# Wide products for every down unit, and 14 low parts per layer made by ACT and an accumulating transfer

## What was changed

All 128 down units are paired. In groups 7 to 20, in the last unit of each four, DVE no longer makes the low part. ACT writes the negated raw weights, scaled by -1 and rounded as the high part is, into the low buffer, and GpSimd issues a transfer that adds the raw weights to it (raw + (-high) = low). SyncE may load the raw buffer anew only when that transfer has landed, and TensorE waits for it before the products with the low part.

```diff
-PAIRED = ((0, 7, 4), (7, 14, 2), (14, 21, 0), (21, 32, 4))
+PAIRED = ((0, 32, 4),)
...
+MOVED_GROUPS, MOVED_COLUMN = range(7, 21), 3
+
+
+def moved(n):
+
+    return n // GROUP in MOVED_GROUPS and n % GROUP == MOVED_COLUMN
+
+
+def moved_until(n):
+
+    return sum(moved(m) for m in range(n))
...
+        def moves(layer, n):
+
+            return 16 * (layer * moved_until(NK) + moved_until(n + 1))
...
+                def load_behind_moved(c, i):
+
+                    n = u["down"] + c
+                    slot = raw[n % RAW]
+                    if c == MOVED_COLUMN:
+                        sp.wait_ge(hi_done, i * GROUP + (n - RAW + 1))
+                        sp.wait_ge(low_moved, i * 16 + 16 * (layer * moved_until(NK) - MOVED_GROUPS.start))
+                    else:
+                        at = u["down"] + GROUP * MOVED_GROUPS.start + c
+                        sp.wait_ge(lo_done, i * (GROUP - 1) + (lows(at) - (GROUP - 1) * (MOVED_GROUPS.start + 1)))
+                    sp.dma_start(slot[:, :], downs(i, c)).then_inc(landed[n % RAW], 16)
...
                         if k % 2 == 0:
-                            pool.wait_ge(used, unit0[layer]["query"] + PACE_FROM[m] + k // 2)
+                            at = PACE_FROM[m] + k // 2
+                            pool.wait_ge(used, unit0[layer]["query"] + at)
+                            n = at - QUERY_UNITS + 2
+                            if moved(n):
+                                pool.wait_ge(low_begun, moves(layer, n) // 16)
+                                pool.dma_start(w_lo[(unit0[layer]["down"] + n) % SPLIT][:, :].bitcast(F32),
+                                               raw[(unit0[layer]["down"] + n) % RAW][:, :], accum_op=ALU.add
+                                               ).then_inc(low_moved, 16)
...
+                def begin_low(n):
+
+                    s = u["down"] + n
+                    act.wait_ge(landed[s % RAW], 16 * (s // RAW + 1))
+                    act.wait_ge(used, s - SPLIT + 1)
+                    act.activation(w_lo[s % SPLIT][:, :], raw[s % RAW][:, :], ACT.Copy, scale=-1.0).then_inc(low_begun, 1)
+
                 searched = SLOTS_FROM + SLOT * (ITEMS - FIRST_ITEMS + 1)
                 for n in range(searched):
                     split_hi(u["down"] + n + AHEAD)
+                    if moved(n + AHEAD + 1):
+                        begin_low(n + AHEAD + 1)
...
-                    split_lo_halves(u["down"] + n + AHEAD)
+                    if not moved(n + AHEAD):
+                        split_lo_halves(u["down"] + n + AHEAD)
...
+            def low_ready(n, i=0):
+
+                for layer, e in enumerate(unit0):
+                    if e["down"] <= n < e["up"] and moved(n - e["down"]):
+                        pe.wait_ge(hi_done, n + 1)
+                        pe.wait_ge(low_moved, moves(layer, n - e["down"]))
+                        return
+                pe.wait_ge(lo_done, i * GROUP + lows(n))
```

More of the change, by code:

```diff
@@ L248, in build @@
         lo_done = sem("lo_done")
+        low_begun = sem("low_begun")
+        low_moved = sem("low_moved")
         used = sem("used")
@@ L329, in build, with lows @@
         l0 = [dict(mix=0, up=MIX_OPERANDS), dict(mix=MIX_OPERANDS + NK, up=MIX_OPERANDS + NK + FT)]
+        def lows(n):
+            return n + 1 - sum(moved(g - e["down"]) for e in unit0 for g in range(e["down"], e["up"]) if g <= n)
+        def moves(layer, n):
+            return 16 * (layer * moved_until(NK) + moved_until(n + 1))
         block = ctx.enter_context(nc.Block())
@@ L338, in load @@
                 if not (isinstance(i, int) and n < RAW):
-                    sp.wait_ge(lo_done, i * GROUP + (n - RAW + 1))
+                    sp.wait_ge(lo_done, i * GROUP + lows(n - RAW))
                 sp.dma_start(raw[n % RAW][:, :], source).then_inc(landed[n % RAW], 16)
@@ L368, in _ @@
                 stream(u["query"], QUERY_UNITS, queries, 1)
-                stream(u["down"], NK, rows(down_units[layer]))
+                downs = rows(down_units[layer])
+                def load_behind_moved(c, i):
[8 more added lines that the diff above has]
+                    sp.dma_start(slot[:, :], downs(i, c)).then_inc(landed[n % RAW], 16)
+                with sp.Fori(0, MOVED_GROUPS.start + 1) as i:
+                    for c in range(GROUP):
+                        load(u["down"] + c, downs(i, c), i)
+                with sp.Fori(MOVED_GROUPS.start + 1, MOVED_GROUPS.stop + 1) as i:
+                    for c in range(GROUP):
+                        load_behind_moved(c, i)
+                with sp.Fori(MOVED_GROUPS.stop + 1, NK // GROUP) as i:
+                    for c in range(GROUP):
+                        n = u["down"] + c
+                        sp.wait_ge(lo_done, i * GROUP + (lows(n + GROUP * MOVED_GROUPS.stop) - GROUP * (MOVED_GROUPS.stop + 1)))
+                        sp.dma_start(raw[n % RAW][:, :], downs(i, c)).then_inc(landed[n % RAW], 16)
                 def up_weights(c, i):
@@ L1325, in low_first @@
                         sum_of(n - 1)
-                    split_lo_half(u["down"] + n + AHEAD, 0)
+                    if not moved(n + AHEAD):
+                        split_lo_half(u["down"] + n + AHEAD, 0)
                 def low_second(n):
-                    split_lo_half(u["down"] + n + AHEAD, 1)
+                    if not moved(n + AHEAD):
+                        split_lo_half(u["down"] + n + AHEAD, 1)
                 low(0)
@@ L1493, in three @@
                 return pe.matmul(out_ap, lo_s, hi_m, start=False, stop=stop)
+            def low_ready(n, i=0):
[5 more added lines that the diff above has]
+                pe.wait_ge(lo_done, i * GROUP + lows(n))
             def transposed(n, bank, read, i=0, group=GROUP, norm=None, amid=None):
                 s = n % SPLIT
-                pe.wait_ge(lo_done, i * group + (n + 1))
+                low_ready(n, i)
                 if read is not None:
@@ L1518, in pairs @@
                               start=k == 0, stop=False)
-                pe.wait_ge(lo_done, i * GROUP + (n + 1))
+                low_ready(n, i)
                 for k in range(KD):
@@ L1679, in v_columns @@
                                 s = (u["mix"] + 4 * c + n) % SPLIT
-                                pe.wait_ge(lo_done, i * 8 + (u["mix"] + 4 * c + n + 1))
+                                pe.wait_ge(lo_done, i * 8 + lows(u["mix"] + 4 * c + n))
                                 for kk in range(2):
@@ L1776, in _ @@
                 for c in range(GROUP):
-                    pe.wait_ge(lo_done, u["up"] + c + 1)
+                    low_ready(u["up"] + c)
                     pe.wait_ge(l_lo_first, GROUP * layer + c + 1)
```

## What the kernel has to compute

```python
def peer(h, w_query, sub_keys, expert_down, expert_up):
    ...
    q = (x @ w_query).reshape(T, PEER_HEADS, 2, D_HALF)
    s = jnp.einsum('thcd,hckd->thck', q, sub_keys).astype(jnp.float32)
    s1, i1 = lax.top_k(s[:, :, 0], PEER_TOPK)
    s2, i2 = lax.top_k(s[:, :, 1], PEER_TOPK)
    ...
    gate = jax.nn.softmax(top_s, axis=-1).astype(h.dtype)
    ...
        a = jax.nn.gelu(jnp.einsum('cd,chkd->chk', xc, expert_down[ic]))
        return jnp.einsum('chk,chkd->cd', a * gc, expert_up[ic])
```

## Baseline

| | before |
|---|---|
| time, median of 3 runs | 1925.58 us (1925.45 to 1926.43) |
| profiled execution, span from first to last instruction | 1870.0 us |
| profiled execution, its own time | not recorded |
| TensorE busy | 1844.9 us, 99% |
| DVE busy | 1464.1 us, 78% |
| ACT busy | 1005.2 us, 54% |
| GpSimd busy | 633.0 us, 34% |
| mean granted TensorE clock | 0.999 |

### Its profile

The page is one execution under the profiler, slowest core; times in us unless marked ns, Lnnn a source line. Parts: engine busy times, 40 slices in busy tenths (PEclk is TensorE's granted clock), DMA queues, the critical chain, the costliest instruction groups (busy, mean ns, idle before and its releaser), DMA issues.

```text
span 1870.0 us, 35652 instructions
## 1 busy us (share of the span) xinstructions
PE 1844.9 (99%) x10528; PEld 1613.3 (86%) x10528; DVE 1464.1 (78%) x3510; ACT 1005.2 (54%) x1678; POOL 633.0 (34%) x626
## 2 busy tenths in 40 slices
PE   7999999999999999999999999999999999999998
PEld 6878899998888888888899988899998888888887
DVE  5879999998677766667577789999998676667676
ACT  5655554455465565555444455554455455655554
POOL 1405777778710000000102104777777710000000
PEclk9999999999999999999999999999999999999999
DMA  7985666666678778986859845666666678777775
GB/s 232 344 296 172 190 189 183 186 180 198 192 244 242 241 242 281 289 304 198 303 163 327 287 164 163 192 192 182 184 185 190 193 231 248 240 241 241 242 242 186
DMA packets 159646, 420.65 MB, mean 225 GB/s; under 512 B 32443, under 2 KB 66267, under 8 KB 159036
## 3 DMA queue, kind: packets, MB, share of 16 engines
q1 hardware_dynamic: 130844, 371.32, 64.4%
q0 software_dynamic: 28704, 48.07, 7.6%
HBM read 382.30 MB, written 37.00 MB: 224 GB/s over the span
## 4 chain that ended last, share of the span: by engine, by line
PE 94%; DVE 3%; DMA 2%; ACT 1%; issue 1%; SPq 0%; POOL 0%; DVEq 0%; POOLq 0%; ACTq 0%
PE psum L1491 21%; PE psum L1493 21%; PE psum L1492 21%; PE psum L1517 19%; PE psum L1521 10%; PE psum L1739 1%; DVE w_lo L831 1%; DMA raw<-in_query 1%; PE psum L1706 1%; DMA g_t<-gates 1%; DVE big L905 0%; DMA raw<-in_attn_units 0%; PE psum L1607 0%; PE psum L1596 0%; PE psum L1628 0%
## 5 line engine op out<-in xcount | busy, mean ns | idle before, releaser
L519 ACT CAST w_hi<-raw 128x1024 fp32r<-128x1024 f32 x636 | 669.1, 1053 | 308.5 <-PE psum L1493 284.1
L453 POOL DMA_INDIRECT gates<-whole,address x512 | 558.3, 1090 | 251.3 <-issue 157.1
L1491 PE MATMUL psum<-w_hi,l_hi 128*128 128x512 f32 x1152 | 452.6, 393 | 1.7 <-DVE l_lo L1416 0.7
L1493 PE MATMUL psum<-w_hi,l_lo 128*128 128x512 f32 x1152 | 449.1, 390 | 0.0
L1492 PE MATMUL psum<-w_lo,l_hi 128*128 128x512 f32 x1152 | 448.8, 390 | 0.0
L831 DVE TENSOR_TENSOR w_lo<-raw,w_hi 128x1024 fp32r<-128x1024 f32 x348 | 421.9, 1219 | 30.9 <-ACT w_hi L519 30.9
L1517 PE MATMUL psum<-x_both,w_hi 128*128 128x512 f32 x1616 | 407.5, 394 | 0.0
L1517 PEld LDWEIGHTS psum<-x_both,w_hi 128*128 128x128 f32 x1616 | 290.5, 189 | 51.9
L742 ACT COPY big<-psum 128x256 f32<-128x256 f32 x256 | 95.3, 372 | 352.3 <-PE psum L1521 229.8
L847 DVE TENSOR_TENSOR w_lo<-raw,w_hi 128x512 fp32r<-128x512 f32 x392 | 266.7, 684 | 22.2 <-ACT w_hi L519 19.3
L1491 PE MATMUL psum<-x_both,w_hi 128*128 128x256 f32 x960 | 274.7, 286 | 6.4 <-DVE x_both L893 4.5
(11 more groups left out here) (156 smaller groups left out, 1591.2 us busy)
## 6 DMA issues: line engine op xcount, KB each, us to landing
raw<-in_down SPq DMA_DIRECT2D x256, 512.0 KB
raw<-in_up SPq DMA_DIRECT2D x256, 512.0 KB
raw<-in_sg_units SPq DMA_DIRECT2D x72, 512.0 KB
gates<-zeros POOLq DMA_DIRECT2D x64, 512.0 KB, 7.1
g_t<-gates SPq DMA_DIRECT2D x248, 128.0 KB, 4.3
raw<-in_query SPq DMA_DIRECT2D x32, 512.0 KB
raw<-in_attn_units SPq DMA_DIRECT2D x20, 512.0 KB
gates<-whole,address POOLq DMA_INDIRECT x512
```

Of the source, the lines that this page charges most:

```text
L453: pool.indirect_dma_start(flat, bass.IndirectOffsetOnAxis(address[:, TOPK * m + k:TOPK * m + k + 1], 0), whole[:, t, head, k:k + 1], None, ...
L519: act.copy(w_hi[n % SPLIT][:, :], raw[n % RAW][:, :]).then_inc(hi_done, 1)
L1491: pe.matmul(out_ap, hi_s, hi_m, start=start, stop=False)
L1493: return pe.matmul(out_ap, lo_s, hi_m, start=False, stop=stop)
```

## Expected

TensorE, taken as never idle in the down stages, sets the end: 84 units at 0.087 us save 7.3 us, giving 1918.3 us; some transfer waits make 1920 us likeliest, between 1917 and 1954 us in 8 cases of 10.

## On the chip

Change in run time: +0.51%.

The kernel after took 1933.47 us (median of 5 runs, 1924.29 to 1937.2) against 1925.45 us before (5 runs, 1922.58 to 1926.43). The ratio is 1.0051, with a 95% interval of 1.0034 to 1.0068: 8 us slower, where 5 us faster was forecast as the likeliest case. The profiled execution of the kernel after took 1924.29 us, the fastest of its five, so its trace shows less of the loss than most executions have.

The account below looks back on a forecast made before the run.

Parts of the forecast that it names:

- the likeliest case: Whole kernel: most transfers just make it, with some waits, 1920 us; chance of faster by over 0.2%: 0.44.
- The pairing removes 84 x 0.087 = 7.3 us from TensorE: Down stages: 84 units go from 2.88 to 2.79 us on a never idle TensorE, giving 1918.3 us.
- DVE stays just inside its budget: Down stages: each newly paired unit adds about 0.4 us to DVE, each moved unit removes about 1.3 us; nearly even.
- ACT has room for the negation of one unit in four: Down stages: ACT, busy 22 of 44 us, can take the negation of one unit in four.
- A transfer has 7.4 us, and most just make it: Moved units: 2 x 2.79 + 1.84 = 7.4 us from issue to need; similar 512 KB transfers took 7.1 and 7.4 us.
- GpSimd has 1.38 us per scatter, two per unit, so it can be late as well: Down stages: GpSimd, which issues the transfers, also has two scatters per unit, about 1.38 us each, and can be late.
- The transfers land 1 us late in all 28 moved units, about 1946 us: Moved units: strongest slower case, TensorE waits 28 us, about 1946 us; chance of slower overall 0.41.

## Afterwards

### Why the prediction was wrong

The main cause of the 8 us is that the 14 low parts per layer which go by a transfer, one in each of 14 neighbouring groups, come round too slowly: in the kernel after TensorE waited for them in 22 of 28 moved units, 31.0 us in all. With a moved unit in every second group only, the whole kernel took 1920.6 us beside a before of 1923.97 us (ratio 0.9982, interval 0.9964 to 0.9999), where the kernel after stood at 1933.47 us beside 1925.45 us (1.0051, 1.0034 to 1.0068). With all units paired and no low part moved it took 1920.06 us.

Two chains are each longer than the 11.17 us that TensorE needs for four paired units. The first is a closed loop through the raw buffer. There are four raw buffers and one moved unit in four, so every moved unit of a stretch lies in the same buffer: load, negation by ACT, issue, accumulating transfer, and only then the next load, 12.4 us in the round shown. The second is GpSimd's queue: one transfer and eight scatters of gates took it 11.6 to 13.2 us in the rounds in which it waited for nobody, and its delay is also a term of the loop. The loop is shown by itself. With every second scatter left out GpSimd waits for ACT instead, and the change still costs 17.0 us (1871.90 to 1888.94 us), with rounds of 12.2 us; with every second group moved in that kernel, 22 waits of 19.1 us become 5 of 3.0 us. Which of the two sets the round in the whole kernel is not shown: moving every second group relieves both. But the loop is enough for the size of the loss. Beside the pairing alone, moving 14 low parts per layer cost 11.4 us where GpSimd had half of its scatters (1877.51 to 1888.94 us), and an estimated 12 us where it had all (from the ratios 0.9988 and 1.0051 to the kernel before, both on some 1924 us).

Point by point:

- *The pairing removes 84 x 0.087 = 7.3 us from TensorE.* The unit times were right: in the kernel before with every second scatter left out, 28 paired units took 78.2 us and 28 unpaired ones 80.6 us. But the sum took for granted that nothing else would become late, and that TensorE is never idle before. The first trace shows that; the timed executions do not. A second trace of the unchanged kernel had a span of 1924.8 us instead of 1870.0 us. In the whole kernel the pairing alone took 1920.06 us against 1923.17 us, ratio 0.9988, which is not clear of no gain at all (0.9974 to 1.0002).

- *DVE stays just inside its budget.* DVE was not what TensorE waited for in the kernel after, so this is about right, and it was the right thing to look at: with every second scatter of gates left out, which nearly halves GpSimd's work and takes the late signals away, pairing with every low part on DVE cost 5.6 us (1871.90 to 1877.51 us), because DVE was busy 79.58 of 80 us. Moving 7 low parts per layer took 4.7 us of that back (1872.76 us). Moving 14 cost 11.4 us more than moving none (1888.94 us).

- *ACT has room for the negation of one unit in four.* Right in busy time, but the negation sits in the loop: ACT waited for the load 20 times, 25.1 us.

- *A transfer has 7.4 us, and most just make it.* This is the step that failed. The time was counted back from TensorE to the pace of GpSimd's issue, for one transfer by itself, as if the negated weights and a free GpSimd were always there at that moment. The estimate of 7.1 to 7.4 us for the transfer was near enough: where TensorE waited, it was 4.8 to 7.3 us from the issue to the low part in the kernel after, and 5.5 to 7.7 us with half of the scatters. What was left out is what starts each round. SyncE now waits for the transfer before it loads the same buffer, so a round is 3.5 us to the next negation, 1.1 us of negation, the delay of GpSimd and the transfer. In the round shown the transfer was issued at 287.78 and TensorE was ready at 291.91: it had 4.1 us instead of 7.4, and took 5.1. The loop stood in the change itself; its 3.5 us were measured only afterwards, but with 1.1 and 7.4 us less than 2.7 us were left for the load.

- *GpSimd has 1.38 us per scatter, two per unit, so it can be late as well.* True, and it needed a sum: eight scatters at 1.38 us are 11.0 us, and one transfer with its gap, 1.27 us in the trace after, makes 12.3 us for units that take 11.17 us. That is what was seen, 11.6 to 13.2 us. It is not the whole cause, as the change still cost 17.0 us with half of the scatters left out. How large its part is stays open: no run of the whole kernel takes the loop away and leaves GpSimd as full as it was.

- *The transfers land 1 us late in all 28 moved units, about 1946 us.* This was the forecast's case for a slower kernel, and it is close to what was seen, 22 waits of 31.0 us. The price was too high: it was set against the kernel before alone, without the gain of the pairing and without the gaps that this kernel has already. With half of the scatters left out the same change cost 17.0 us (1871.90 to 1888.94 us) instead of 8. Nearly all of that difference lies in the pairing: alone it cost 5.6 us there, and in the whole kernel it gained 3 us or nothing. It is likely, though only argued, that TensorE's waits for DVE fell there into gaps in which it would have stood anyway.

The Trainium skill, page "DMA: Bandwidth & Descriptors", section "Anatomy of one DMA — SWDGE (gpsimd) path", gives 2.0 us plus the bytes over 436 GB/s, which is an estimate of 3.2 us for these 512 KB. The traces do not agree: where TensorE waited, it was 4.8 to 8.3 us from GpSimd's issue to the start of the low part, with the loads of weights running beside the transfers. The same page, section "SWDGE vs HWDGE vs iDMA", says that a transfer that accumulates has to be issued by GpSimd; no run here tried another engine.

What stays open: a copy of the same size without accumulation was not run, so how much of the 4.8 to 8.3 us the addition takes is not known. Nor was the whole kernel run with more raw buffers, which would take the loop away and leave GpSimd's queue.

### What to carry to other kernels

When a buffer is freed by a longer chain than before, add up the whole round of that buffer (load, every reader, the wait of the next load) and hold it against the time between its uses; being on time for one consumer is not enough. Do the same for the engine that issues the transfer: all that it issues in a round, with the gaps between, has to fit. Moving fewer units, so that no two neighbouring groups go through the same buffer, kept part of the relief of DVE (4.7 us with half of the scatters left out) and nearly all waits were gone; in the whole kernel it was no faster than the pairing alone (1920.6 and 1920.06 us). Before a sum is built on a trace, hold its span against the measured times: a trace 55 us shorter than the times shows another execution than the one to be made faster.

### What the runs showed of the hardware

Leaving out scatters of single gates, which are indirect transfers, made engines faster that have nothing to do with them. With every second one left out (256 of 512), the kernel before went from 1923.97 to 1871.90 us, although TensorE did the same work and nobody waits for a scatter in the down stages except GpSimd itself. In the slower execution ACT and GpSimd saw the end of a TensorE unit late (evicted at 189.61 instead of 188.1 us), with distances between evictions up to 8.8 us instead of 2.8; in the kernel before with half of the scatters no distance but the first is over 3.05 us. What holds the signals back was not found, nor why the first trace, with all scatters, has none of it.

After TensorE stood idle for some 2 us in that execution (1.11 and 1.08 us busy in the two stretches of 2 us before 340 us), its granted clock was lower for about 4 us: 0.61 and 0.54 in the rows, so near the level of 1.2 GHz instead of 2.4.

```profile
336.00:338.00 2.00, 1.11 (x8) 0.94 (x7) 0.42 (x3) 0.00 (x0) 1.59 (x2) 1.00 0.55 109
338.00:340.00 2.00, 1.08 (x6) 0.72 (x6) 0.00 (x0) 0.39 (x2) 0.47 (x2) 1.00 0.43 164
340.00:342.00 2.00, 2.00 (x13) 2.00 (x12) 1.04 (x5) 1.69 (x3) 1.70 (x2) 0.61 0.01 0
342.00:344.00 2.00, 2.00 (x12) 2.00 (x11) 1.97 (x8) 0.56 (x1) 1.44 (x2) 0.54 0.35 29
```
